# Two transformer blocks on one core: tokens kept column by column, narrower neighbourhood attention, and a new order of output products and choice

### What does this kernel compute?

```python
def neighbourhood_attention(q, k, v, rpb):
    rows = S // GRID_W                                   # 8 rows, GRID_W = 64
    cols = jnp.arange(GRID_W)
    col_start = jnp.clip(cols - NA_COLS // 2, 0, GRID_W - NA_COLS)
    col_idx = col_start[:, None] + jnp.arange(NA_COLS)[None, :]
    ...
        k_win = k_band[:, :, col_idx]                    # 8 rows x 16 columns
        s = einsum('bchd,bkcwhd->bhckw', q_r, k_win) * scale + bias
        p = softmax(s over 128 keys)

mixed = concat([rms_norm(o_a, out_norm_a), rms_norm(o_b, out_norm_b)])
x = x + gate1 * (mixed @ w_out)
h2 = modulate(rms_norm(x, norm2_g), shift2, scale2)
x = x + gate2 * peer(h2, w_query, sub_keys, u_experts, v_experts)

def peer(h, ...):                                        # per 128 tokens
    qh = (xc @ w_query).reshape(128, 8, 256)
    s1, s2 = scores against 128 + 128 keys; top 16 of each; top 16 of the 256 sums
    z = einsum('td,thkd->thk', xc, u_experts[idx]); a = gelu(z) * softmax(vs)
    return einsum('thk,thkd->td', a, v_experts[idx])
```

### Which lines change?

- Tokens are reordered on the host: place 8c + r of the kernel holds grid row r, column c. A tile is now 16 whole columns, so the keys that a neighbourhood head of a tile needs lie in one stretch: 192 keys for tiles 0 and 3, 256 for tiles 1 and 2. Value rows of the neighbourhood heads lie in blocks shifted by 64 tokens, with the two ends in a block of their own (`ends`).
- Window heads still need tokens in the order of the sequence: their queries are put in that order when they leave PSUM, and their half of the mixed output (`mixA`) is put back column by column when it is copied.
- All 32 window units come first, then all 32 neighbourhood units. One bias load of 256 KB serves two heads. The window bias is loaded before the projections end.
- The output product of tile 0 is laced into the neighbourhood units; the choice of tile 0 starts ahead of the output products of tiles 1 to 3, and 28 steps lie before the first gather, not 50.
- `w_query` comes in four tiles; the first is loaded during attention, the other three behind it, after the keys.

```diff
-UNITS = [(i, g, h) for i in range(NT) for g in (1, 0) for h in (range(8) if g else (0, 4, 1, 5, 2, 6, 3, 7))]
+UNITS = [(i, 0, h) for i in range(NT) for h in (0, 4, 1, 5, 2, 6, 3, 7)] + [(i, 1, h) for i in range(NT) for h in range(8)]
+NU = len(UNITS)
+BAND = ((0, 192), (64, 320), (192, 448), (320, 512))
+PARTS = (((0, 0, 64, 3), (64, 0, 128, 0)), ((0, 0, 128, 0), (128, 0, 128, 1)), ((0, 0, 128, 1), (128, 0, 128, 2)), ((0, 0, 128, 2), (64, 64, 128, 3)))
...
 PERIOD = 20
-BEFORE = 50
+LEAD = 8
+BEFORE = LEAD + PERIOD
...
+QUERY_AT = {1: (0, range(0, 4)), 2: (0, range(4, 8)),
+            **{LEAD + PERIOD * (u - 1) + step: (u, (k,)) for u in range(1, 16) for k, step in enumerate((2, 3, 4, 6, 7, 8, 10, 11))}}
+QUERY_OUT_AT, TURN_AT, TURN_OUT_AT, COMPARE_AT, SCORE_AT = (unit_steps(*p) for p in ((3, 12), (4, 14), (5, 15), (6, 17), (7, 18)))
...
+            e.dma_start(bias_a, a["bias_a"].rearrange("h p j -> p h j")).then_inc(s["d_ba"], 16)
...
+            for n in range(4):
+                load_bias(n)
+            for half in (0, 1):
+                e.dma_start(w_out[:, :, H[half]], wout_v[:, :, H[half]]).then_inc(s[f"d_wout{half}"], 16)
+            q.wait_ge(s["v_s"], 64)
+            e.dma_start(w_q[0], a["w_query"][0].rearrange("p (k n) -> p k n", k=8)).then_inc(s["d_wq0"], 16)
+            for n in range(4, 16):
+                load_bias(n)
+            q.wait_ge(s["p_o"], NU)
             for n in range(2):
                 e.dma_start(keysT[n], a["keysT"][:, 1024 * n:1024 * n + 1024]).then_inc(s["d_keys"], 16)
+            for n in range(1, 4):
+                e.dma_start(w_q[n], a["w_query"][n].rearrange("p (k n) -> p k n", k=8)).then_inc(s[f"d_wq{n}"], 16)
...
             def scores(u):
-                lo, hi = span(i, g)
-                nk = hi - lo + 1
+                lo, hi = keys_of(u)
...
-                e.matmul(bank[2 + u % 2][:, 0:128 * nk], qT[rows, m, 128 * i:128 * i + 128],
-                         kT[rows, km, 128 * lo:128 * hi + 128], start=True, stop=True).then_inc(s["p_s"], 1)
+                e.matmul(bank[2 + u % 2][:, 0:hi - lo], qT[rows, m, 128 * i:128 * i + 128],
+                         kT[rows, km, lo:hi], start=True, stop=True).then_inc(s["p_s"], 1)
...
 # TensorE, transposes and value products: one per entry of parts_of(u), two for a neighbourhood unit
+                for c, (first, r0, r1, block_v) in enumerate(parts):
+                    last = e.matmul(bank[t % 2][:, 64 * h:64 * h + 64], probT[u % 3][r0:r1, c, :], v1[r0:r1, block_v, c0:c0 + 64],
+                                    start=(c == 0), stop=(c == len(parts) - 1))
...
 # TensorE, the attention loop
+                if 40 <= u < 44:
+                    mix_a(u - 40)
+                if u == 47:
+                    mix_b(0)
+                if 49 <= u < 57:
+                    project_out(0, (u - 49) // 4, (2 * (u - 49) % 8, 2 * (u - 49) % 8 + 1))
...
 # TensorE, the steps ahead of the gathers
-            for n in range(BEFORE):
+            for t in range(BEFORE):
                 next(stream)
-                if n >= 12:
-                    next(other_out, None)
-            for _ in other_out:
-                pass
+                for i in (1, 2, 3):
+                    step = t - 6 * (i - 1)
+                    if step == 3:
+                        mix_b(i)
+                    if 5 <= step < 9:
+                        project_out(i, (step - 5) // 2, range(4 * (step % 2 == 0), 4 * (step % 2 == 0) + 4))
...
 # ScalarE, the attention loop: sums, roots and scales of the output norms
+                if u in (12, 20, 28, 36):
+                    sums((u - 12) // 8)
+                if u == 36:
+                    root(0, 4)
+                if 39 <= u < 43:
+                    scale(u - 39)
+                if u == 43:
+                    sums(4)
+                    root(4, 5)
+                if u == 46:
+                    scale(4)
+                if u in (52, 60):
+                    sums(5 + (u - 52) // 8)
+                if u == 58:
+                    square_x(0)
+                if u == 59:
+                    root_x(0)
...
 # VectorE, the steps ahead of the gathers
+            for t in range(BEFORE):
                 next(stream)
+                if t == 1:
+                    root_inverse(5, 8)
+                for i in (1, 2, 3):
+                    step = t - 6 * (i - 1)
+                    if step == 4:
+                        mix_b(i)
+                    if step in (7, 9):
+                        add_out(i, (step - 7) // 2)
+                    if step == 13:
+                        norm2(i)
+                    if step == 14:
+                        shift2(i)
...
+_PLACES = np.arange(512) % 8 * 64 + np.arange(512) // 8
...
-    r = {"x": f["x"][0], "c": f["c"].reshape(8, 128).T, "w_ada": f["w_ada"][0], "b_ada": f["b_ada"]}
+    r = {"x": f["x"][0][_PLACES], "c": f["c"].reshape(8, 128).T, "w_ada": f["w_ada"][0], "b_ada": f["b_ada"]}
...
-    return r.results[0]["out_y"].reshape(1, S, D)
+    return r.results[0]["out_y"][np.argsort(_PLACES)].reshape(1, S, D)
```

More of the change, by code:

```diff
@@ L89, with unit_steps, tile_of, out_done @@
 PERIOD = 20
-K_STEPS = (2, 4, 6, 9, 11, 13, 15, 17)
-BEFORE = 50
+LEAD = 8
+BEFORE = LEAD + PERIOD
+CHOOSE_END = LEAD + 16 * PERIOD
 SPARSE = (2, 1, 2, 2, 1, 2, 2, 1)
-BEHIND = PERIOD + 9
+def unit_steps(first, later):
+    return {**{first: 0}, **{LEAD + PERIOD * (u - 1) + later: u for u in range(1, 16)}}
+H2T_AT = {0: 0, **{LEAD + PERIOD * (4 * i - 1): i for i in range(1, NT)}}
+QUERY_AT = {1: (0, range(0, 4)), 2: (0, range(4, 8)),
+            **{LEAD + PERIOD * (u - 1) + step: (u, (k,)) for u in range(1, 16) for k, step in enumerate((2, 3, 4, 6, 7, 8, 10, 11))}}
+QUERY_OUT_AT, TURN_AT, TURN_OUT_AT, COMPARE_AT, SCORE_AT = (unit_steps(*p) for p in ((3, 12), (4, 14), (5, 15), (6, 17), (7, 18)))
+GATE_AT = {LEAD + PERIOD * u + 17: u for u in range(16)}
+def tile_of(u):
+    return u // 8
+def out_done(t):
+    return 4 * t + 4 if t < 4 else 16 + 2 * (t - 4) + 2
+def mix_bank(i):
+    return 6 if i == 0 else (i - 1) % 2
+def out_bank(i, half):
+    return (7, 6)[half] if i == 0 else (i - half) % 2
 def project_bank(c):
     return (4, 6, 7)[c % 3]
-def span(i, g):
-    return (max(0, i - 1), min(NT - 1, i + 1)) if g == 0 else (0, NT - 1)
+def keys_of(u):
+    i, g, h = UNITS[u]
+    return (128 * max(0, i - 1), 128 * min(NT - 1, i + 1) + 128) if g == 0 else BAND[i]
+def parts_of(u):
+    i, g, h = UNITS[u]
+    first = max(0, i - 1)
+    return PARTS[i] if g else [(128 * c, 0, 128, first + c) for c in range(min(NT - 1, i + 1) - first + 1)]
 PLAN_MLP = []
@@ L150, in block_program @@
         tmp = tile("tmp", 92, 1024)
-        mixT = [tile(f"mixT_{n}", 96 + 4 * n, 1024).rearrange("p (k q) -> p k q", k=8) for n in range(2)]
-        w_q = tile("w_q", 108, 16 * 1024).rearrange("p (k n) -> p k n", k=8)
+        mixA = tile("mixA", 96, 2048).rearrange("p (k q) -> p k q", k=4)
+        mixB = [tile(f"mixB_{n}", 176 + 2 * n, 512).rearrange("p (k q) -> p k q", k=4) for n in range(2)]
+        w_q = [tile(f"w_q_{n}", kb, 4096).rearrange("p (k n) -> p k n", k=8) for n, kb in enumerate((140, 124, 108, 156))]
         h2T = tile("h2T", 172, 1024).rearrange("p (k q) -> p k q", k=8)
@@ L414, in _, with scores @@
                 ada_total(i + 8)
+            def scores(u):
+                i, g, h = UNITS[u]
+                lo, hi = keys_of(u)
+                m, km, par = (h % 4, 0, h // 4) if g == 0 else (4 + h // 2, 1 + h // 2, h % 2)
+                rows = slice(64 * par, 64 * par + 64)
+                q.wait_ge(s["a_q"], m + 1)
+                q.wait_ge(s["v_k"], km + 1)
+                if u < 2:
+                    q.wait_ge(s["v_va"], 2)
+                else:
+                    q.wait_ge(s["v_s"], 2 * (u - 2) + 1)
+                e.matmul(bank[2 + u % 2][:, 0:hi - lo], qT[rows, m, 128 * i:128 * i + 128],
+                         kT[rows, km, lo:hi], start=True, stop=True).then_inc(s["p_s"], 1)
             q.wait_ge(s["v_hT"], 8)
@@ L418, in _ @@
                 c = m // 2
+                if m == 14:
+                    q.wait_ge(s["a_end"], 1)
+                    q.wait_ge(s["v_end"], 1)
+                if m == 17:
+                    scores(0)
+                    scores(1)
                 wv = [w[c % 2].rearrange("p (k n) -> p k n", k=8) for w in (win_hi, win_lo)]
@@ L441, in _ @@
                             i = j - 14 if j < 18 else j - 18
-                            t = product(b[:, 0:256], [h[:, k, 128 * i:128 * i + 128] for h in hT], [w[:, k, :] for w in wv], k == 0, k == 7)
+                            t = product(b[:, 0:256], [h[:, k, 64 + 128 * i:192 + 128 * i] for h in hT] if i < 3 else [h[:, k, :] for h in ends], [w[:, k, :] for w in wv], k == 0, k == 7)
                     t.then_inc(s["p_proj"], 1)
@@ L475, in transposes @@
                     q.wait_ge(s["v_pt"], u // 2)
```

(221 more changed lines are left out.)

289 lines of the change are left out of this document (92 added, 197 removed).

### What did one profiled run look like?

The page is one execution under the profiler, slowest core; times in us unless marked ns, Lnnn a source line. Parts: engine busy times, 40 slices in busy tenths (PEclk is TensorE's granted clock), DMA queues, the critical chain, the costliest instruction groups (busy, mean ns, idle before and its releaser), DMA issues. The chain is left out here.

```text
span 2388.3 us, 22066 instructions
## 1 busy us (share of the span) xinstructions
PE 2133.6 (89%) x7016; PEld 1172.2 (49%) x7016; DVE 1387.9 (58%) x3071; ACT 907.1 (38%) x2284; POOL 911.2 (38%) x537
## 2 busy tenths in 40 slices
PE   5989998899898999897789999999877998999999
PEld 4767753333333333333233333333335555788887
DVE  5852645777778777776654455444466564432432
ACT  2213541344445444444343334333334443331321
POOL 0320000666655566673566775677710000000000
PEclk9997999999999999999899999999987899999999
DMA  9534231999999999999999999999912002223231
GB/s 325 187 124 150 76 141 49 412 421 418 417 405 414 390 421 418 415 417 405 422 418 415 422 417 404 415 422 421 421 57 101 9 1 71 80 97 105 89 106 53
DMA packets 152324, 653.77 MB, mean 274 GB/s; under 512 B 11000, under 2 KB 63120, under 8 KB 85648
## 3 DMA queue, kind: packets, MB, share of 16 engines
q0 software_dynamic: 73728, 536.90, 54.5%
q1 hardware_dynamic: 77616, 114.33, 14.2%
q10 hardware_dynamic: 864, 1.13, 0.2%
HBM read 650.23 MB, written 2.10 MB: 273 GB/s over the span
## 5 line engine op out<-in xcount | busy, mean ns | idle before, releaser
L646 PE MATMUL bank<-ring,diag 128*128 128x512 f32 x2048 | 997.9, 613 | 154.5 <-ACT diag L1114 152.8
L347 POOL DMA_INDIRECT ring<-in_uv,idx x512 | 848.2, 1657 | 702.0 <-DVE red L1576 236.2
L1637 DVE CUSTOM_DVE_ANT_0 zjunk<-ring,o 128x1024 bf16<-128x1024 f32 x512 | 627.2, 1225 | 452.7 <-DMA ring<-in_uv,idx 452.4
L646 PEld LDWEIGHTS bank<-ring,diag 128*128 128x128 f32 x2048 | 364.5, 190 | 726.6 <-ACT diag L1114 455.8
L1108 ACT ACTIVATE zg<-z 128x1 f32<-128x1 f32 x512 | 103.6, 202 | 687.3 <-DVE z L1637 686.6
L1114 ACT ACTIVATE diag<-ident,weight 128x128 f32<-128x128 f32 x512 | 205.4, 401 | 17.2
L614 PE MATMUL bank<-w_inb,hTb 128*128 128x512 f32 (+1 forms) x320 | 145.0, 555 | 0.7 <-ACT hTb L1102 0.7
L1848 DVE TENSOR_TENSOR ml_lo<-mlp_raw,ml_hi 128x2048 fp32r<-128x2048 f32 x32 | 73.4, 2292 | 114.4 <-ACT ml_hi L1252 114.4
L581 PE MATMUL bank<-w_q,h2T 128*128 128x512 f32 x256 | 129.5, 593 | 2.0 <-ACT h2T L1027 2.0
L1252 ACT ACTIVATE ml_hi<-mlp_raw 128x2048 fp32r<-128x2048 f32 x32 | 61.1, 1908 | 121.8 <-PE bank L379 107.6
L377 PE MATMUL bank<-hTm_hi,ml_hi 128*128 128x512 f32 x256 | 100.9, 394 | 1.6 <-DVE hTm_lo L1843 1.6
(11 more groups left out here) (236 smaller groups left out, 2598.4 us busy)
## 6 DMA issues: line engine op xcount, KB each, us to landing
ada_w<-in_w_ada SPq DMA_DIRECT2D x24, 1024.0 KB
mlp_raw<-in_w_up SPq DMA_DIRECT2D x16, 1024.0 KB, 5.4
mlp_raw<-in_w_down SPq DMA_DIRECT2D x16, 1024.0 KB, 5.0
win_raw<-in_w_in SPq DMA_DIRECT2D x9, 1024.0 KB, 8.8
w_inb<-in_w_in SPq DMA_DIRECT2D x8, 1152.0 KB, 26.9
bias_b<-in_bias_b SPq DMA_DIRECT2D x32, 256.0 KB, 2.9
w_q<-in_w_query SPq DMA_DIRECT2D x4, 2048.0 KB, 15.2
ring<-in_uv,idx POOLq DMA_INDIRECT x512
```

The costliest lines, as they stand in the source:

```text
L347: e.indirect_dma_start(ring[n % RING], None, a["uv"], bass.IndirectOffsetOnAxis(ap=idx[i][:, j:j + 1], axis=0)).then_inc(s[f"d_ring{n % RI ...
L646: t = e.matmul(bank[2 * (i % 2) + half], diag[n % 4], ring[n % RING][:, 1024 + 512 * half:1536 + 512 * half], start=(j == 0), stop=(j == 127))
L1637: e.tensor_tensor_reduce(out=zjunk, in0=ring[n % RING][:, 0:1024], in1=h2[:, i, :], scale=1.0, scalar=0.0, op0=ALU.mult, op1=ALU.add, accu ...
```

### What were the times without the change?

| what | value |
|---|---|
| median of three runs | 2393.69 us |
| the profiled execution, its own time | 2390.08 us |
| its span in the trace | 2388.3 us |
| TensorE busy | 2133.6 us (89%) |
| VectorE / ScalarE / GpSimd busy | 1387.9 / 907.1 / 911.2 us |
| attention on TensorE, second pair of scores to last value product | 201.9 to 337.5 us |
| last output product of a tile drained to SBUF | 404.1 us |
| first gather starts | 417.0 us |
| granted TensorE clock, mean | 0.965 |

### What was expected?

TensorE, in program order, was taken to bound the stretch ahead of the gathers. Terms -22 - 5 + 3 + 3 - 4 = -25 us, rounded to -26 for earlier first scores, gave 2367 us, range 2354 to 2382.

### Did it help?

The kernel now needs 0.77% less time.

The changed kernel took 2379.47 us (median of seven runs, 2373.67 to 2380.96) where the kernel before took 2393.69 (seven runs): a ratio of 0.9923, 95% interval 0.9899 to 0.9948. That is 14.2 us less by the medians; the ratio goes by the means (2377.6 and 2396.0), which lie 18.4 us apart. The forecast was 26 us less. The profiled execution after has a span of 2377.6 us.

The account below looks back on a forecast made before the run.

Parts of the forecast that it names:

- TensorE sets the start of the gathers: Ahead of the gathers TensorE in program order is the bound; an earlier first gather should move the end by as much.
- Narrow keys: Attention: at 0.65 us plus 0.35 us a block, taking two blocks from 32 neighbourhood units saves 22 us.
- the wait for the bias: Start of attention: the first eight neighbourhood units waited for bias behind other loads; window units first save 5 us.
- What the order brings: Attention and behind: bias wait -5 us, table switches +3, output product inside attention +3, behind attention -4.
- the three table switches: Attention: ScalarE switches tables for three square roots instead of one while units run, costing 3 us.
- the output product inside attention: Attention: all 32 records of tile 0's output product lie inside, where 25 lay before, costing 3 us.
- Behind attention: Last value product to first gather: fewer product records and an earlier choice, partly offset by a later query product; net -4 us.
- The way to the other side: Attention: chain no longer hides, units stay near 1.9 us, products stall choice; saving vanishes, 2396 us; no chance of its own.

### Why the forecast had the direction right and the gain too large

**The main cause.** The change made the kernel 14.2 us faster by the medians because neighbourhood units touch two blocks of keys and not four: with all 512 keys scored again and the rest of the change kept, the kernel was as fast as before (ratio 1.0012). The gain stayed short of the forecast because TensorE ran 50 us of attention, and 16 us at its end, at half clock. With products that nobody reads put into six idle stretches of TensorE, and nothing else altered, the clock stayed full from 200 to 311 us, the first gather started at 386.3 us instead of 404.9, and the kernel took 2361.2 us (ratio 0.9879 to the kernel before, 0.9848 to 0.9909) instead of 2379.5. Against the kernel before in the same rounds that is 27.9 us less, so the fills are worth 14 us by that count and 18 by the plain medians. The gap that started the 50 us was not made by narrowing: it lies between window units of two blocks, and with the order alone it is there too. There, with four-block units next, the clock was back after 11 us; with narrow units next it took 50.

**That TensorE sets the start of the gathers, and the gathers pass an earlier start on to the end: right.** The first gather moved from 417.0 to 404.9 us, and the stretch of the gathers stayed 1324 to 1327 us long (420 GB/s before and 422 after, from 480 to 520 us). With six idle stretches filled, the first gather came 18.6 us earlier again and the span of the profiled execution was 17.7 us shorter (2377.6 to 2359.9).

**Narrow keys, forecast 22 us from a straight line through the times of units at full clock: the step that failed.** With the new order kept but all 512 keys scored again the first gather started at 418.8 us, so narrowing was worth 13.9 us there (13.8 to 21.6 by the measured times, as they are compared). The line itself held at full clock and was even cautious: a pair of two-block units took 2.2 to 2.4 us where 2.7 was taken. What was left out is that the clock is no constant of the stretch: behind 243 us the first pairs took 3.5 to 4.0 us, at a granted clock of 0.50. The trace of the kernel before already showed this: a granted clock of 0.51 from 203 to 227 us, behind 2.4 us of idle.

```profile
203.00:227.00 24.00, 24.00 (x96) 18.37 (x95) 8.80 (x28) 8.55 (x21) 0.00 (x0) 0.51 0.91 328
```

The forecast put 5 us on the wait for the bias there, said nothing of the clock behind it, and did not ask where the next such place would be. In the changed kernel it was at 239 us, where VectorE adds the sink, inverts the sums and weighs a finished tile (1.9 us, from 237.6 to 239.4) ahead of the maximum that the next scores wait for. Units of three blocks cover that: 0.33 and 0.34 us of idle at two such places. Units of two blocks don't: 0.86 us, and the clock went. Those are window units, two blocks before the change too; the new order put narrow units behind them. With that place filled by products that nobody reads, the clock was full there and fell 12 us later.

```profile
225.70 0.91 PE L476 MATMUL bank<-kT,qT 64*128 64x384 f32 x2
226.95 0.91 PE L476 MATMUL bank<-kT,qT 64*128 64x384 f32 x2 [0.34 <-DVE mx L1452]
...
238.32 0.70 PE L476 MATMUL bank<-kT,qT 64*128 64x256 f32 x2
239.88 0.81 PE L476 MATMUL bank<-kT,qT 64*128 64x256 f32 x2 [0.86 <-DVE mx L1452]
```

The Trainium skill, TensorE: Matmul & The Clock Gate, section "A second HAM failure mode: psum-queue depth-cycling", tells of a kernel whose frequent short idle moments between groups of matmuls made the clock swing and cost throughput. The traces here agree in part: idle moments of under a microsecond stood before the fall (0.34 and 0.86 us in the rows above), but then the clock did not swing, it stayed at half for 50 us in which TensorE was busy for 49.5.

**What the order brings, forecast 3 us with the part behind attention: wrong by 5 us, and small.** With the order alone the last value product ended at 342.0 us, where 336.9 was measured before and about 338 expected, and the first gather started at 418.8 where it had been 417.0; the kernel took 2393.3 us, ratio 1.0012 (0.999 to 1.0033). With the window units first and their bias loaded early the half clock at the start is gone (200 to 241 us at 0.99 or more), but with the order alone 21 us at half clock came back further on, behind the gap at 239 us and after the table loads, and some 7 us more behind 336 us. That this is why the order gave nothing is read from the trace; no run kept the clock full with the order alone. What the three table switches and the output product inside attention cost, 3 us each in the forecast, was not measured apart.

**Behind attention, forecast 4 us less from the last value product to the first gather: right,** 80.1 us before and 77.0 after. Whether putting the choice of tile 0 ahead of three output products did this, or the smaller rest of output products, was not tried apart.

**The time itself** landed inside the stated range of 2354 to 2382 us, but 2.5 us from its upper end. At the first gather, of 26 us forecast 12.1 came: narrowing brought 8 us less than its term and the order 5 less, both to the same side.

**The way to the other side, that at two blocks the chain through VectorE and ScalarE holds the units at 1.9 us each: wrong.** Units did take 1.7 to 2.0 us each for a time, but at half clock and with TensorE busy throughout. At full clock the pairs took 2.2 to 2.4 us, so the chain did not hold them at 1.9 us each; with six idle stretches filled the first gather even started earlier.

**What stays open.** The falls at 252.5 and 317.5 us in the run with three stretches filled came with no idle stretch of over 0.6 us just before them, and with an extra product in each unit the first of them came later and was shorter. And with six stretches filled an idle moment of 0.87 us at 264 us left the clock full, as did one of 2.26 us at 307.7 us between four-block units of the kernel before. So the clock does not hang on one gap alone, and the runs fit that it also depends on how full TensorE is around it; by what rule, they do not tell.

### What carries over to other kernels?

When a change shortens the units of a loop that is bound by TensorE, read the granted clock of that stretch and the places where TensorE idles even for half a microsecond: a gap that longer units cover can open, and with short units behind it the clock may stay down for tens of microseconds (50 here, where longer units had it back in 11). In the forecast, price the stretch at both levels of the clock and not only at the one of before. If the clock falls after the change, put products that nobody reads where TensorE waits (here rows of some 11 us in six places moved the first gather 18.6 us forward). It may also help to take the other engines' work at the end of a tile and the table loads off the way of the next scores; that was not tried here.

### What did the runs show of the hardware?

- TensorE stayed at half clock for 50 us while it was busy 49.5 of them with value products of 64 columns, 128x128 transposes and scores of 192 to 256 keys; the full clock came back between 291 and 292 us, some 3 us into the first 512-column products (start 288.04). That these brought it back is not shown: with three stretches filled it came back at 279.8 us, ahead of the first of them at 281.70.

```profile
286.86 0.64 PE L529 MATMUL bank<-ident,prob 128*128 128x128 f32 x2
287.29 0.95 PE L548 MATMUL bank<-v,probT 128*128 128x64 f32 x4
288.04 3.68 PE L580 MATMUL bank<-w_out,mixA 128*128 128x512 f32 x4
291.64 0.70 PE L476 MATMUL bank<-kT,qT 64*128 64x256 f32 x4
```

- With the order alone it was back after 11 and 10 us (at 251.4 and 275.3 us) without any product of 512 columns by 128 rows: the first time 4 us behind the first scores of a four-block unit, the second among four-block units throughout.
- An idle moment of 0.86 us stood before a fall of the clock at 240.3 us in the changed kernel; one of 0.87 us at 264.3 us, with six stretches filled, left the clock at 1.00, and so did one of 2.26 us at 307.7 us in the kernel before.
- A change of ScalarE's table from exponential to square root and back took 2.9 us in all, from 251.5 to 254.4 us in the run with three stretches filled, the square root among them: two loads of 1.28 us and next to nothing between.
